# The scatter ahead of the turn, the gather behind it: a new order of small TensorE and ScalarE steps in a mixture-of-experts pass

### Which function is being tuned?

```python
def moe_ffn(h, w_router, b_router, w_gate, b_gate, w_up, b_up, w_down, b_down):
    logits = (h @ w_router + b_router).astype(jnp.float32)
    top_vals, top_idx = lax.top_k(logits, TOP_K)
    gates = jax.nn.softmax(top_vals, axis=-1)
    ...
    def expert_block(args):
        e, toks, wts = args
        xb = h[toks]
        g = xb @ w_gate[e] + b_gate[e]
        u = xb @ w_up[e] + b_up[e]
        g = jnp.minimum(g, SWIGLU_LIMIT)
        u = jnp.clip(u, -SWIGLU_LIMIT, SWIGLU_LIMIT)
        act = (u + 1.0) * (g * jax.nn.sigmoid(SWIGLU_ALPHA * g))
        return (act @ w_down[e] + b_down[e]) * wts[:, None].astype(h.dtype)

    ys = lax.map(expert_block, (block_e, row_tok.reshape(NB, EXPERT_BLOCK),
                                row_w.reshape(NB, EXPERT_BLOCK)))
    return jax.ops.segment_sum(ys.reshape(rows, D), row_tok, num_segments=N)
```

### Which lines change?

TensorE: in every pass but the first, `spread` moves from behind `turn_gu` to ahead of it; `gather` moves, in every pass, from ahead of `turn_gu` to behind `turn_gates`. ScalarE: the copy of the turned gates (`GT`) now comes ahead of the sigmoid, and the copy of the gathered rows (`rows_out`) behind it. No instruction is added or taken away.

```diff
@@ -606,11 +606,11 @@
                     act.wait_ge(biases_done, 2)
                     act.activation(bias_of(1), banks[TURNED_BANK][:, :].rearrange("p (h m q) -> p h m q", h=2, q=TABLE),
                                    ACT.Copy).then_inc(biasu_ready, 1)
-                rows_out(p + 2)
+                act.wait_ge(G_turned, p + 1)
+                act.activation(GT, banks[Y_BANK][:, 0:SEQ], ACT.Copy).then_inc(GT_ready, 1)
                 act.wait_ge(gate_clamped, p + 1)
                 act.activation(sg, g_part, ACT.Sigmoid, scale=ALPHA).then_inc(sig_ready, 1)
-                act.wait_ge(G_turned, p + 1)
-                act.activation(GT, banks[Y_BANK][:, 0:SEQ], ACT.Copy).then_inc(GT_ready, 1)
+                rows_out(p + 2)
                 act.wait_ge(unit_used[UNITS - 1], p + 1)
                 act.activation(yrows, banks[Y_BANK][:, :], ACT.Copy).then_inc(yrows_ready, 1)
 
@@ -926,16 +926,14 @@
                 if first:
                     biases(Y_BANK, bg, bg_in)
                     biases(TURNED_BANK, bu, bu_in)
-                    gather(p + 2)
                     pe.wait_ge(biasg_ready, 1)
                     pe.wait_ge(biasu_ready, 1)
-                    turn_gu(p)
                 else:
-                    gather(p + 2)
+                    spread(p)
                     pe.wait_ge(gu_biased, p)
-                    turn_gu(p)
-                    spread(p)
+                turn_gu(p)
                 turn_gates(p)
+                gather(p + 2)
                 turn_x(p + 2)
                 pe.wait_ge(act_ready, p + 1)
                 pe.wait_ge(GT_ready, p + 1)
```

### Where does the old version spend its time?

The page is one execution under the profiler, slowest core; times in us unless marked ns, Lnnn a source line. Parts: engine busy times, 40 slices in busy tenths (PEclk is TensorE's granted clock), DMA queues, the critical chain, the costliest instruction groups (busy, mean ns, idle before and its releaser), DMA issues.

```text
span 1102.0 us, 17184 instructions
## 1 busy us (share of the span) xinstructions
PE 923.9 (84%) x6829; PEld 372.6 (34%) x6829; DVE 230.0 (21%) x681; ACT 158.2 (14%) x356; POOL 13.8 (1%) x35
## 2 busy tenths in 40 slices
PE   7999979999997897666669999999879765656897
PEld 4565543333332332221213333333223211111332
DVE  3245441122221221111101222221212110111221
ACT  1223211111110111000001111111101000000111
POOL 1100000000000000000000000000000000000000
PEclk9999986999999998888789999999999786878999
DMA  9963238969999999999999999999999999999995
GB/s 322 410 260 153 87 137 360 420 266 422 422 421 422 420 422 421 421 420 422 421 421 422 422 420 421 422 421 420 421 421 420 422 420 421 421 421 421 420 422 235
DMA packets 64378, 421.13 MB, mean 382 GB/s; under 512 B 8012, under 2 KB 9192, under 8 KB 15176
## 3 DMA queue, kind: packets, MB, share of 16 engines
q1 hardware_dynamic: 62656, 419.77, 92.4%
q10 hardware_dynamic: 1672, 0.62, 0.2%
HBM read 419.32 MB, written 1.05 MB: 381 GB/s over the span
## 4 chain that ended last, share of the span: by engine, by line
PE 42%; DMA 30%; SPq 18%; DVE 5%; issue 2%; ACT 2%; DVEq 0%; ACTq 0%; POOL 0%
SPq L381 18%; DMA ring<-w_up 17%; PE bank L856 16%; PE bank L872 9%; DMA ring<-w_down 7%; PE bank L673 4%; DMA acc<-w_up 3%; DMA wout_a<-w_up 2%; PE bank L833 2%; PE sums L673 2%; DVE wout_a L1238 2%; PE bank L739 2%; PE bank L885 1%; PE sums L739 1%; DVE wout_a L1252 1%
## 5 line engine op out<-in xcount | busy, mean ns | idle before, releaser
L856 PE MATMUL bank<-ring,wout_a 128*32 128x512 f32 x2792 | 397.0, 664 | 129.4 <-DMA ring<-w_up 106.8
L856 PEld LDWEIGHTS bank<-ring,wout_a 128*32 128x32 f32 x2792 | 115.4, 117 | 396.5 <-issue 395.5
L872 PE MATMUL bank<-ring,wout_a 128*32 128x512 f32 x1424 | 169.3, 605 | 23.1 <-DVE wout_a L1252 16.0
L1238 DVE TENSOR_TENSOR wout_a<-bank,qT_a 128x512 f32<-128x512 f32 x48 | 33.2, 692 | 728.4 <-PE bank L885 728.4
L602 ACT ACTIVATE wout_a<-bank 128x512 f32<-128x512 f32 x48 | 28.7, 597 | 497.1 <-PE bank L856 497.1
L902 PE MATMUL sums<-wout_a 64*128 64x512 f32 x384 | 95.4, 615 | 0.8 <-ACT wout_a L615 0.8
L872 PEld LDWEIGHTS bank<-ring,wout_a 128*32 128x32 f32 x1424 | 48.4, 110 | 109.9 <-issue 63.1
L833 PE MATMUL bank<-xs,wout_a 128*32 128x256 f32 x784 | 58.4, 413 | 1.6 <-DVE wout_a L1207 1.6
L615 ACT ACTIVATE wout_a<-bank 128x512 f32<-128x512 f32 x48 | 28.7, 598 | 196.4 <-PE bank L872 196.4
L833 PEld LDWEIGHTS bank<-xs,wout_a 128*32 128x32 f32 x784 | 32.7, 120 | 40.0 <-issue 34.7
L856 PE MATMUL bank<-acc,wout_a 128*32 128x512 f32 x168 | 44.6, 656 | 0.0
(11 more groups left out here) (186 smaller groups left out, 539.9 us busy)
## 6 DMA issues: line engine op xcount, KB each, us to landing
ring<-w_gate SPq DMA_DIRECT2D x128, 1024.0 KB, 26.2
ring<-w_down SPq DMA_DIRECT2D x117, 1024.0 KB, 26.1
ring<-w_up SPq DMA_DIRECT2D x105, 1024.0 KB, 26.6
acc<-w_up SPq DMA_DIRECT2D x12, 1024.0 KB, 26.3
wout_a<-w_up SPq DMA_DIRECT2D x11, 1024.0 KB, 26.6
ring<-w_in SPq DMA_DIRECT2D x9, 1024.0 KB, 14.3
wout_a<-w_down SPq DMA_DIRECT2D x6, 1024.0 KB, 25.0
acc<-w_down SPq DMA_DIRECT2D x5, 1024.0 KB, 26.6
```

The source lines that it names most:

```text
L856: last = pe.matmul(banks[ROWS_BANK][q * SLOTS:(q + 1) * SLOTS, :], x_k, unit(e, 2 * j + side)[:, at:at + 512], start=(k == 0), stop=(k == ...
L872: last = pe.matmul(banks[Y_BANK][q * SLOTS:(q + 1) * SLOTS, :], act_t[:, act_at(k):act_at(k) + SLOTS], unit(e, u)[:, at:at + 512], start=( ...
L1238: dve.tensor_tensor(gu.rearrange("p (b s) -> p b s", s=SLOTS), banks[TURNED_BANK][:, :].rearrange("p (b s) -> p b s", s=SLOTS), bias_p[:, ...
```

### How long did it take before?

| | |
|---|---|
| median of 3 runs | 1100.6 us (1099.68 to 1103.81) |
| profiled execution: its time, its span | 1103.81 us, 1102.0 us |
| TensorE matmuls busy | 923.9 us, 84% |
| VectorE busy | 230.0 us, 21% |
| ScalarE busy | 158.2 us, 14% |
| DMA, mean over the span | 382 GB/s |
| granted TensorE clock, mean | 0.923 of full speed |
| chain that ended last | PE 42%, DMA 30%, SPq 18%, DVE 5% |

### What did the forecast say?

The loop over experts was taken as bound by the weight stream and, early and at the end, by TensorE passes; 4.5 + 2.7 - 0.5 = 6.7 us slower gave 1107.3 us, range 1103.5 to 1111.5.

### What happened to the run time?

The kernel after the change takes 1111.82 us (median of 4 runs, 1107.73 to 1112.86), against 1100.88 us before (1099.68 to 1103.81). The profiled executions are 8.2 us apart (spans of 1110.2 and 1102.0 us); the profiled one of before was the slowest of its runs.

A forecast was written before the change was run, and what follows sets the result against it.

The forecast's parts named there:

- a pass loses about 0.9 us: Ahead of the turn, spread (1.92 us) replaces gather (1.03 us), so the turn and the downs come about 0.9 us later.
- the forecast's strongest alternative: Queue slack absorbs the longer stream gap; a pass loses only about 0.4 us, about 1103 us; faster 0.05, same 0.27.
- about 1.2 us of idle TensorE behind the turn: Behind the turn only 0.3 us gate turn, 1.03 gather and 0.38 token turn remain to hide; TensorE idles about 1.2 us.
- five passes behind the last awaited transfer pay in full: Five passes in the chain behind 1021.5 us, with no wait for weights, cost 5 x 0.9 = 4.5 us.
- three passes ahead of the stream's gap pay: Three full passes before the weight stream restarts near 242 us add 2.7 us of idle stream.
- elsewhere the pass waits for weights and the delay vanishes: In the passes outside those counted, the pass waits for weights and the delay vanishes, so nothing is added.
- The prediction gave the first pass 0.5 us for its order: The first pass, which has no spread, gives back about 0.5 us.

### Why the prediction had the right sign and too small a size

The main cause of the measured slowdown (1100.88 to 1111.82 us, ratio 1.0094): the change puts the spread, 1.92 us of TensorE work, ahead of the turn that starts the activation chain, where the gather with 1.03 us stood. Each pass that TensorE bounds grows from 14.76 to 15.70 us. In the profiled executions this costs 4.7 us in the five passes at the end, 2.8 us in three early passes, and 4.2 us in between, where TensorE now frees buffers too slowly to keep the weight stream at its rate. With only half of each spread in the new order (the other half left out) the pass is 14.85 us and the kernel takes 1100.96 us, no slower than before; with the old order and 0.86 us of repeated gather ahead of the turn it takes 1113.62 us, as slow as the change.

The forecast was 6.7 us more than the first three runs of before, 1107.3 us with a range of 1103.5 to 1111.5. The median of 1111.82 us lies 0.3 us above that range; the ratio applied to the median of the same first runs (1100.6 us) gives 1110.9, just inside it. The sum was too small because a term of 4.2 us was put at nothing.

**That a pass loses about 0.9 us: right.** The prediction subtracted what stood ahead of the turn from what stands there now, 1.92 - 1.03, and expected the serial chain behind the turn to keep its length and to cover the rest. The trace has 0.94 us more per pass, and not the 0.4 us by which the forecast's strongest alternative would have ended not slower. The chain from the turn to the down matmuls went from 3.43 to 3.35 us: spread or gather, what lies beside it is covered. The Trainium skill, page "TensorE: Matmul & The Clock Gate", section "Step-by-step: what each phase is for", has only weight loads pulled ahead and the matmuls themselves in program order; the trace agrees, since the turn starts 1.92 us after the spread although the rows that it turns were copied 1.2 us earlier. Had the sum been taken from the list of waits, it would have gone wrong. TensorE gained a wait of 0.70 us per pass for ScalarE's copy of the gathered rows, 34.1 us in all, and it costs nothing. The forecast had about 1.2 us of idle TensorE behind the turn, and this wait lies inside it: with the 0.34 us for the activation it makes 1.04 us. It ends before the activation that the down matmuls wait for, and it was still 34.1 us when half of the spread was left out and the loss was gone.

**That five passes behind the last awaited transfer pay in full: right.** The last four of them grew from 68.81 to 72.57 us, 0.94 each. With the repeated gather in the last three experts alone the kernel was about 3.0 us slower (1104.25 against 1101.79 us), and that trace has four passes with 3.44 us, 0.86 each.

**That three passes ahead of the stream's gap pay: right.** From expert 1 to expert 2's last pass it is 47.27 us, 2.83 more than before. The later stretches show that such an early shift reaches the end. In the execution with half spreads that pass began 6.65 us earlier than in the kernel before, and the last awaited landing came 7.1 us earlier (1014.43 against 1021.54 us); in the one with the gather repeated only in the last three experts it was 1.49 us earlier, and the landing 1.36 us. No kernel with a delay there alone was run.

**That elsewhere the pass waits for weights and the delay vanishes: wrong, and this is the missing part.** In the trace of the kernel before, TensorE waits for no weights from 571.24 to 751.57 us, a stretch that holds nearly all of the 11 passes of experts 14 to 18. By the forecast's own condition, that passes count in which no transfer is awaited, they should have been looked at; the stream at 421 GB/s made them seem free. But TensorE also feeds the queue of that stream, by freeing buffers. An expert's 12 transfers of 1,048,576 bytes take 29.9 us at 421 GB/s. Expert 14 has three passes, 44.3 us at 14.76 each, and uses up most of the queue: when its last pass frees the first buffer, only 6.6 us are left until the last issued transfer lands (4.8 us after the change). Then come experts with two passes. Two took 29.5 us before, just less than 29.9, so what is left grew, to 6.9 us in expert 15 and 7.2 in expert 16, and the stream never slowed. At 15.70 us two passes take 31.4 us, and it shrinks to 3.1 and 1.9 us; with half of each spread left out it was 7.6 and 7.7. So the stream falls from 421 to between 377 and 381 GB/s in the 15 us stretches where the queue runs low. The last transfer of expert 16 lands 1.0 us later than before the change, that of expert 17 4.0 us later and that of expert 19 5.2. From 250 us up to these, and behind them, the lag hardly moves (1.0 to 1.1 us and 5.0 to 5.2), and there the step holds: the delay vanishes. From expert 2's last pass to the last awaited landing it is 784.62 us after and 780.38 before: 4.2 us that no later stretch gives back, because the stream is at its limit there. With the repeated gather in experts 14 to 18 alone that length was 783.93 us, 3.55 more, and the kernel took 1105.71 against 1101.79 us, by the ratio about 2.9 us more. The trace of the kernel before already held the comparison, 29.5 against 29.9 us, and also the time from issue to landing: 9 to 24 us for the transfers issued between 600 and 700 us, where it is 26 to 30 us with the queue full.

**What gives some back.** The three terms make 2.8 + 4.2 + 5 x 0.94 = 11.7 us, and 10.3 us were measured. In the profiled pair, 2.0 us come back up to expert 1 and 1.7 us in the 16 matmuls behind the last awaited landing, which leaves 8.0 us of the 8.2 between the spans. Both times TensorE's clock stood at its full level after the change and at the half level before: expert 0's 32 down matmuls took 3.64 us instead of 6.37, and those 16 took 1.92 instead of 3.61. The prediction gave the first pass 0.5 us for its order. From the start of the second block of bias matmuls to the start of the down matmuls it was 8.73 us before and 8.53 after, so the order itself gives 0.2 us. The mean granted clock was higher in every run after the change (0.937 to 0.947 of full speed in 13 runs) than in any before it (0.916 to 0.931 in 28). That the change causes the better clock in these two places isn't shown: busy time by stretches has the full clock there also in an execution with the old first pass (gather repeated in the last three experts only), and lets it fall again behind it. The clock is the column before the last two; first the kernel before, then the one after, then that one.

```profile
182.00:184.00 2.00, 2.00 (x17) 1.19 (x10) 0.00 (x0) 0.96 (x2) 0.00 (x0) 0.50 0.62 219
188.00:190.00 2.00, 2.00 (x12) 0.39 (x8) 0.00 (x0) 0.00 (x0) 0.00 (x0) 0.50 1.00 422
```

```profile
182.00:184.00 2.00, 1.38 (x6) 1.14 (x6) 0.16 (x1) 0.52 (x1) 0.00 (x0) 0.50 0.84 268
188.00:190.00 2.00, 2.00 (x24) 0.52 (x16) 0.49 (x2) 0.00 (x0) 0.00 (x0) 1.00 1.02 430
```

```profile
182.00:184.00 2.00, 1.97 (x24) 1.15 (x21) 0.33 (x1) 1.55 (x3) 0.00 (x0) 1.00 1.03 420
188.00:190.00 2.00, 2.00 (x16) 0.63 (x12) 0.00 (x0) 0.00 (x0) 0.00 (x0) 0.50 0.99 416
```

The Trainium skill, page "TensorE: Matmul & The Clock Gate", section "Part 1: The HAM clock gate (the "warmup" mystery)", has two states that a kernel will see, 1.2 and 2.4 GHz, and says that one kernel can run a different number of its first matmuls at the lower one from run to run. The rows agree: 0.50 or 1.00 of full speed, and from 182 to 184 us one or the other for the same code (the first and the third block above).

### What carries over to other kernels?

Ask of every small step that stands ahead of the start of a serial chain whether it could stand beside the chain instead: the shorter step belongs ahead, the longer one beside it, and a wait that appears on the side that ends earlier costs nothing. When a loop feeds a queue by freeing buffers, a full queue is slack only as far as it reaches: compare the loop's time per refill with the queue's time per refill, here 29.5 against 29.9 us. Once the first passes the second, each refill eats the difference out of what is queued, and the loop costs time as soon as that runs low; so look for a long refill just ahead, here the expert with three passes, that has already used up most of the queue. Passes without any wait are the place to look, also where the stream runs at its limit.

### What did the runs show of the hardware that was not expected?

One and the same program reaches expert 1 at times that differ by up to 3.4 us: 196.72, 196.54, 195.22 and 198.58 us in four executions whose code is equal up to there (the kernel before and the three with the gather repeated in later passes), with the clock at the half level in different stretches, while the next stretch repeats to 0.01 us in the three in which it is the same code (44.44, 44.44 and 44.45 us). For effects under half a per cent the lengths between marks in the trace were sharper than the timed runs, whose interval was 0.25% to either side after 10 runs.

A weight stream that a burst of issues refills just in time still loses rate: in the kernel after, the share stood at 1.01 from 662 to 664 us, at 0.76 (283 GB/s) in the next 2 us and at 0.81 (279 GB/s) in the 2 us behind them, with six transfers issued by 668.90 us. The queue was not empty then: the transfer issued at 647.56 us was still landing, until 666.9 us. In the kernel before, with 7.2 us left at the same point, the rate held.
